# Earlier turning of half the activations, three further weight-chunk homes and a rearranged routing tail in a two-layer trunk kernel

**Profile.** The page is one execution under the profiler, slowest core; times in us unless marked ns, Lnnn a source line. Parts: engine busy times, 40 slices in busy tenths (PEclk is TensorE's granted clock), DMA queues, the critical chain, the costliest instruction groups (busy, mean ns, idle before and its releaser), DMA issues.

```text
span 1949.3 us, 19443 instructions
## 1 busy us (share of the span) xinstructions
PE 1804.7 (93%) x7710; PEld 805.8 (41%) x7710; DVE 484.3 (25%) x1219; ACT 366.6 (19%) x930; POOL 49.5 (3%) x91
## 2 busy tenths in 40 slices
PE   5999999999899998898889999999998999989987
PEld 3555444444433332332255544444444343324322
DVE  1242322444411101101022523224533111101001
ACT  2231322231400100100023222222224010001000
POOL 2100300000000000000000000000000000000000
PEclk8999999999999999999989999999999999999999
DMA  9264412225499999999964453203346999999997
GB/s 376 105 248 174 132 50 63 108 86 225 147 407 430 429 430 430 430 430 430 426 247 180 174 206 101 92 17 108 115 198 240 389 430 425 431 430 429 431 429 307
DMA packets 65533, 532.90 MB, mean 273 GB/s; under 512 B 6752, under 2 KB 6880, under 8 KB 41408
## 3 DMA queue, kind: packets, MB, share of 16 engines
q1 hardware_dynamic: 62320, 527.59, 66.4%
q0 software_dynamic: 3152, 4.47, 0.7%
HBM read 529.16 MB, written 2.88 MB: 273 GB/s over the span
## 4 chain that ended last, share of the span: by engine, by line
PE 73%; DMA 19%; DVE 3%; ACT 3%; issue 1%; SPq 0%; ACTq 0%; DVEq 0%
PE bank L673 66%; DMA ring<-in_w_e 17%; PE bank_pair L673 4%; PE bank L682 4%; DMA ring<-in_w_ada 2%; ACT scr L1739 1%; ACT xn L1649 0%; DVE scr L2084 0%; DVE scr L2257 0%; ACT L1399 0%; ACT xn L1507 0%; DVE scr L2256 0%; DVE x L2369 0%; ACT scr L1725 0%; ACT scr L1727 0%
## 5 line engine op out<-in xcount | busy, mean ns | idle before, releaser
L673 PE MATMUL bank<-ring,scr 128*64 128x512 f32 (+1 forms) x2176 | 535.3, 606 | 51.2 <-DMA ring<-in_w_e 38.6
L673 PE MATMUL bank<-ring,hT 128*128 128x512 f32 (+2 forms) x1376 | 579.3, 573 | 2.3 <-DVE hT L1822 1.1
L673 PEld LDWEIGHTS bank<-ring,hT 128*128 128x128 f32 x1376 | 257.5, 192 | 264.1 <-issue 248.6
L673 PEld LDWEIGHTS bank<-ring,scr 128*64 128x64 f32 (+1 forms) x2176 | 176.2, 144 | 378.9 <-issue 301.0
L673 PE MATMUL bank<-scr 128*64 128x512 f32 (+4 forms) x1608 | 303.6, 545 | 2.2 <-DVE scr L2358 1.1
L673 PEld LDWEIGHTS bank<-scr 128*64 128x64 f32 (+3 forms) x1608 | 107.6, 148 | 185.1 <-issue 183.3
L1737 ACT ACTIVATE scr<-bank 128x512 f32<-128x512 f32 x32 | 19.1, 597 | 697.4 <-PE bank L673 697.4
L2354 DVE TENSOR_TENSOR scr<-scr,bank 128x512 f32<-128x512 f32 x32 | 22.0, 688 | 490.2 <-ACT scr L1737 490.2
L682 PE MATMUL bank<-cst,scr 128*128 128x128 f32 (+1 forms) x506 | 84.3, 287 | 36.4 <-ACT scr L1739 24.9
L682 PEld LDWEIGHTS bank<-cst,scr 128*128 128x128 f32 (+1 forms) x506 | 59.7, 157 | 100.3 <-issue 55.3
L673 PE MATMUL bank<-ring,csw 128*32 128x512 f32 x384 | 50.5, 668 | 25.6 <-DMA ring<-in_w_ada 22.8
(11 more groups left out here) (254 smaller groups left out, 1091.9 us busy)
## 6 DMA issues: line engine op xcount, KB each, us to landing
ring<-in_w_e SPq DMA_DIRECT2D x124, 2048.0 KB, 19.0
scr<-in_w_e SPq DMA_DIRECT2D x64, 2048.0 KB, 19.4
ring<-in_w_ada SPq DMA_DIRECT2D x24, 2048.0 KB, 9.5
ring<-in_w_in SPq DMA_DIRECT2D x20, 2048.0 KB, 9.2
ring<-in_w_out SPq DMA_DIRECT2D x4, 2048.0 KB, 8.6
ring<-in_w_in SPq DMA_DIRECT2D x4, 1552.0 KB, 14.6
ring<-in_w_in SPq DMA_DIRECT2D x4, 1536.0 KB, 11.9
ring<-in_w_br SPq DMA_DIRECT2D x4, 1024.0 KB, 4.8
```

The lines of the kernel that those rows point to most:

```text
L673: ins = pe.matmul(out, lhsT, rhs, start=start, stop=stop, **kw)
```

**Old kernel.**

| | before |
|---|---|
| time, median of 3 runs | 1944.97 us (1942.23 to 1945.27) |
| profiled execution: its time | 1951.08 us |
| profiled execution: span | 1949.3 us |
| TensorE busy | 1804.7 us, 93% |
| VectorE / ScalarE busy | 484.3 us, 25% / 366.6 us, 19% |
| chain that ended last | PE 73%, DMA 19%, DVE 3%, ACT 3%, issue 1% |
| bytes read from HBM | 529.16 MB |

**Reference program.**

```python
for li in range(DEPTH):                       # DEPTH = 2, D_MODEL = 1024
    shift1, scale1, gate1, shift2, scale2, gate2 = silu(c) @ w_ada + b_ada
    h = rmsnorm(x, g_norm1) * (1 + scale1) + shift1
    x = x + gate1 * token_mixers(h)           # w_in, w_br, w_out
    h2 = rmsnorm(x, g_norm2) * (1 + scale2) + shift2
    aff = softmax(h2 @ w_router)
    gval, idx = top_k(aff.T, cap)             # cap 16 (prompt) or 32 (latent) per expert
    xs = h2[idx]
    hid = silu(xs @ w_e1[e]) * (xs @ w_e3[e]) # 1024 x 512, 16 experts
    x = x + gate2 * scatter_add(idx, (hid @ w_e2[e]) * gval)
```

**Change tried.**

1. The turns of chunks 0 to 3 of `xn` leave the rotation and are put, into `banks[4..7]`, ahead of the wait for the last half of `w_ada` 1. Chunks 4 to 7 are turned after `columns(0)`, and the first token tile of `z` waits for each modulated chunk as it comes to it, no longer for all.
2. Three chunks of expert 1's `w_e3` get homes of their own: two in the idle part of `hT`, and one in two halves, in scratch and in `rp`. The load of slot 2 for expert 1 then brings only its fourth chunk. Because of the home in `rp`, the next layer's `rowp` is loaded later.
3. In the routing of the prompt tokens ScalarE copies `affP` before it runs `late_norm(0)`, and zeroes `yo` after the copies of `gP` 0 and a table load; expert 0 waits for `gP` 1 only at its fifth chunk.
4. Matmuls whose results nobody reads (`busy`, and two places in `banks[5]`) are put ahead of TensorE waits: 512 columns once and twice at the start of the second layer, and 256 columns twice and once in each layer's routing.

```diff
--- before.py
+++ after.py
...
     out += [(("row", 0, h), "act") for h in range(2)] + [(("col", 0), "dve")]
-    out += [(("hT", k), "dve" if k % 2 else "act") for k in range(KD)]
+    out += [(("hT", k), "dve" if k % 2 else "act") for k in range(4, KD)]
     out += [(("z", t), "act") for t in range(NT)]
...
+        third = [hT[:, 0:8, :].rearrange("p k t -> p (k t)")[:, i * D:(i + 1) * D] for i in (1, 2)]
+        third_halves = [at(HALF, HALF), rp[:, 0:HALF]]
+
         def chunk(s, k):
...
-        loaded = [sem(f"loaded{i}") for i in range(SLOTS_E + 2)]
+        loaded = [sem(f"loaded{i}") for i in range(SLOTS_E + 3)]
         freed = [sem(f"freed{i}") for i in range(SLOTS_E)]
...
         x_half = lsem("x_half", 1)
+        early = lsem("early_turned", 4)
+        early_act = lsem("early_taken_act", 2)
+        early_dve = lsem("early_taken_dve", 2)
         xn_late = lsem("xn_late", 2)
...
                     w = (w_e1, w_e3, w_e2)[s // 2][li, e, (s % 2) * HALF:(s % 2 + 1) * HALF, :]
+                    if isinstance(e, int) and e == 1 and s == 2:
+                        sp.wait_ge(freed[s], base + before)
+                        sp.dma_start(chunk(s, 3), w.rearrange("(p k) n -> k p n", k=4)[3]).then_inc(loaded[s], 16)
+                        return
                     if not (isinstance(base + before, int) and base + before == 0):
...
+                rows3 = w_e3[li, 1, 0:HALF, :].rearrange("(p k) n -> k p n", k=4)
                 for n in range(3):
                     quarter(n)
+                sp.dma_start(third_halves[1], rows3[2][:, HALF:D]).then_inc(loaded[SLOTS_E + 2], 16)
                 sp.wait_ge(big, now(big, BIG_AT[("gb", 1, 1)] + 1))
...
                 quarter(5)
+                sp.dma_start(third_halves[0], rows3[2][:, 0:HALF]).then_inc(loaded[SLOTS_E + 2], 16)
                 sp.wait_ge(big, now(big, BIG_AT[("gb2",)] + 1))
...
                 quarter(7)
+                for k in range(2):
+                    sp.dma_start(third[k], rows3[k]).then_inc(loaded[SLOTS_E + 2], 16)
                 for e, slots in ((2, (0, 1)), (1, (2, 3, 4, 5)), (2, (2, 3, 4, 5))):
...
-                pool.wait_ge(bo_ready, now(bo_ready, 2))
-                head_rows(li + 1)
                 pool.wait_ge(big_dve, now(big_dve, taken_by(("lgP",))[1]))
...
                 cached(li + 1)
+                head_rows(li + 1)
             li = DEPTH - 1
...
+                def busy(n, cols=512):
+
+                    for _ in range(n):
+                        mm(banks[3][:, 0:cols], ident, cst[:, 0:cols])
+
                 if li:
                     pe.wait_ge(x_final, li * NT)
+                    busy(1)
                 bs = [bank(("row", 0, h)) for h in range(2)]
...
                     for c in range(2):
+                        if v and c:
+                            pe.wait_ge(in_cst0, 16)
+                            pe.wait_ge(xn_ready, now(xn_ready, NT))
+                            for k in range(4):
+                                for t in range(NT):
+                                    turn(banks[4 + k][:, t * P:(t + 1) * P], xn[:, t, k * P:(k + 1) * P],
+                                         signal=early if t == NT - 1 else None)
+                            if li:
+                                busy(2)
                         need(j + c)
...
                 def widths(name):
-                    for k in range(KD):
-                        if k == 0:
-                            pe.wait_ge(xn_ready, now(xn_ready, NT))
+                    for k in range(4, KD):
                         b = bank((name, k))
...
-                def tokens(out, t, j, cols, signal=None, free=False, ks=range(KD)):
+                def tokens(out, t, j, cols, signal=None, free=False, ks=range(KD), ready=None):
                     for k in ks:
+                        if ready is not None:
+                            ready(k)
                         sig = None
...
                 widths("hT")
-                taken(("hT", KD - 2))
-                taken(("hT", KD - 1))
                 need(AT_C)
                 need(AT_C + 1)
+
+                def modulated(k):
+
+                    if k >= 4:
+                        taken(("hT", k))
+                    elif k % 2:
+                        pe.wait_ge(early_dve, now(early_dve, k // 2 + 1))
+                    else:
+                        pe.wait_ge(early_act, now(early_act, k // 2 + 1))
+
                 for t in range(NT):
-                    tokens(bank(("z", t))[:, 0:256], t, AT_C, slice(0, 256), signal=big)
+                    tokens(bank(("z", t))[:, 0:256], t, AT_C, slice(0, 256), signal=big, ready=None if t else modulated)
                 for g in range(4):
...
                 latents_gathered(1)
+                for _ in range(2):
+                    mm(banks[5][:, 0:256], ident, cst[:, 0:256])
                 token_rows(("mkP",), 2, 0, 1)
...
                 mm(b[:, 0:NE], c_("upto"), msk[:, 0, :], signal=big)
+                mm(banks[5][:, 0:256], ident, cst[:, 0:256])
                 pe.wait_ge(xn_late, now(xn_late, 2))
...
                         mm(b[:, k * w:(k + 1) * w], xn[:, 0, cols], Sc[:, 0:n0, :], signal=big if k == 3 else None)
-                for n in range(len(BIG) - 4, len(BIG)):
-                    taken(BIG[n][0])
+                for name in (("mkP",), ("rankP",), ("gP", 0)):
+                    taken(name)
...
                         direct = isinstance(e, int) and e == 0
+                        spread = isinstance(e, int) and e == 1 and s0 == 2
                         for k in range(KD):
                             s = s0 + k // 4
-                            if k % 4 == 0:
+                            if direct and s0 == 0 and k == 4:
+                                taken(("gP", 1))
+                            if spread and k == 0:
+                                arrive(SLOTS_E + 2)
+                            elif k % 4 == 0 or (spread and k == 3):
                                 arrive(s)
                             for h in range(2):
+                                w = chunk(s, k % 4)[:, h * HALF:(h + 1) * HALF]
+                                if spread and k < 2:
+                                    w = third[k][:, h * HALF:(h + 1) * HALF]
+                                elif spread and k == 2:
+                                    w = third_halves[h]
                                 sig = None
...
                                     sig = freed[s] if free_last else last
-                                mm(out[h * 64:(h + 1) * 64, :], XT[:, k, 0:64] if direct else xcur[:, k, :], chunk(s, k % 4)[:, h * HALF:(h + 1) * HALF],
+                                mm(out[h * 64:(h + 1) * 64, :], XT[:, k, 0:64] if direct else xcur[:, k, :], w,
                                    start=k == 0, stop=k == KD - 1, signal=sig)
...
                 A(out_c, in_c, ACT.Identity, bias=modc[:, 2 * which, k, 0:1], scale=gs[:, which, k, 0:1])
-                gave((name, k), A(out_l, in_l, ACT.Identity, bias=modc[:, 2 * which, k, 1:2], scale=gs[:, which, k, 1:2]))
+                ins = A(out_l, in_l, ACT.Identity, bias=modc[:, 2 * which, k, 1:2], scale=gs[:, which, k, 1:2])
+                if k < 4:
+                    ins.then_inc(early_act, 1)
+                else:
+                    gave((name, k), ins)
...
                     for k in range(0, KD, 2):
-                        b = grab((name, k))
+                        if k < 4:
+                            act.wait_ge(early, now(early, k + 1))
+                            b = banks[4 + k]
+                        else:
+                            b = grab((name, k))
                         modulated(name, k, hT[:, k, 0:P], b[:, 0:P], hT[:, k, P:T], b[:, P:T], which)
...
                 A(aff[:, 0, :], aff[:, 0, :], ACT.Exp).then_inc(aff_exp, 1)
-                late_norm(0, st[:, 2, 0:1])
                 b = grab(("affP",))
                 gave(("affP",), A(affT[:, 0:P], b[0:NE, 0:P], ACT.Copy))
+                late_norm(0, st[:, 2, 0:1])
                 XTe = XT[:, :, 0:6 * CE].rearrange("p k (e c) -> p k e c", c=CE)
...
                 ins.then_inc(gl_taken, 1)
-                A(yo, cst[:, 0:HALF], ACT.Copy, scale=0.0).then_inc(yo_ready, 1)
                 b = grab(("gP", 0))
...
                 ahead(ACT.Silu)
+                A(yo, cst[:, 0:HALF], ACT.Copy, scale=0.0).then_inc(yo_ready, 1)
                 act.wait_ge(big_act, now(big_act, nbig[0]))
...
                 for k in range(1, KD, 2):
-                    b = grab((name, k))
+                    if k < 4:
+                        dve.wait_ge(early, now(early, k + 1))
+                        b = banks[4 + k]
+                    else:
+                        b = grab((name, k))
                     V.tensor_scalar(hT[:, k, 0:P], b[:, 0:P], gs[:, which, k, 0:1], modc[:, 2 * which, k, 0:1],
                                     ALU.mult, ALU.add)
```

(8 more changed lines are left out.)

**Effect.** Run time stayed within half a per cent, down by 0.18%.

The changed kernel takes 1941.66 us (median of 20 runs, 1936.53 to 1944.92) against 1944.84 us (20 runs, 1941.32 to 1948.49) before: the ratio is 0.9982, with a 95% interval of 0.9975 to 0.9989. It is faster by 3.2 us. The forecast was 1925.5 us, 19.5 us under the 1944.97 us then known, with a range of 1920 to 1932 us.

A forecast was written before the change was run, and what follows sets the result against it. Bounds: TensorE behind the modulation at a layer's start, the weight stream in the experts' second half. Homes 7.3, routing 3.2, layer starts 6.1 and clock 3.1 us sum to 19.7 us, 1925.3 us; predicted 1925.5 us, between 1920 and 1932 us.

The forecast's parts named there:

- Homes: Expert 1's three chunks (1.57 MB) loaded in routing's idle DMA time: 3.7 us at 430 GB/s, in both layers, 7.3 us.
- has no gap from expert 0's first freed slot on: Experts' weight stream: claimed continuously busy from there, so bytes taken out or earlier resumption move the end one for one.
- Routing: Affinity copy no longer behind the 2.13 us norm, expert 0 not behind a 1.11 us copy: 1.6 us a layer, 3.2 us.
- Layer starts: z starts earlier: 3.7 us in the second layer, some 2.4 us in the first, limited by projection weights; together 6.1 us.
- Unread products: Full TensorE clock at expert 0 and the second layer's start would return 6.3 us; half counted, 3.1 us.

**Why the prediction was right in its direction and wrong in its size.**

**Main cause.** The change gained 3.2 us and not 19.5 because its largest piece, the homes (buffers of their own for three more chunks of expert 1's weights), gained nothing: put alone into the kernel before they gave 1946.6 us against 1944.7, where 7.3 us less were forecast. The weight stream still waited, behind the homes, for buffers that TensorE frees in expert 1. The second cause is TensorE's clock: drops of 1 to 3 us, and the costs of the unread products that were to prevent them, took back most of what the earlier starts gained; this part is read from traces and was not shown by a run of its own. The only part that was timed alone and gained is the routing order: 1942.0 us against 1945.0 (ratio 0.9984, 0.9975 to 0.9993), while the whole change has 0.9982.

**Homes: 7.3 us forecast, none measured. This step failed.** The forecast was that three chunks (1.57 MB) loaded in idle time leave a stream of weights that "has no gap from expert 0's first freed slot on". It had one: the trace before already shows 336, 139 and 336 GB/s at 562 to 568 us, where 430 is full, while the loads wait until expert 1 frees slot 2. The idle 528 to 530 us were read and these were not. The homes hold weights of expert 1 only; once expert 1 has run they are worth nothing, and what can be loaded ahead is again six slots. Put alone into the kernel before, the homes gave 1946.6 us against 1944.7 (ratio 1.0007, 0.9997 to 1.0018) and a dry stream, 66 GB/s at 560 to 562 us. The change without them took 1939.8 us, against 1941.7 with them (ratios to before 0.9970 and 0.9982); with the unread products out as well, the ratios were 0.9980 without homes and 0.9971 with them. So three pairs give losses of about 1.4 and 2.3 us and a gain of 1.8 us, and none comes near 7.3. Refilling the slot that the homes leave free at once, with expert 2's chunks, only moved the pause behind the next slots, and on to 642 to 644 us (344 GB/s), and left the time at 1941.0 us: bytes taken out behind the first dip gained nothing either.

That the stream is tied to TensorE's releases, and not to its bytes, is shown by equal work put on either side. Eight unread products (7 us a layer) added to the changed kernel at the start of expert 1 cost 14.4 us in all; the same ahead of expert 4 cost 3.4 us. In the first layer the start of expert 2 ranges over 9.9 us, but the end of TensorE's first wait for weights follows it at a distance that varies by 1.2 us only, with homes or without:

| kernel | expert 2 starts | first wait ends | distance |
|---|---|---|---|
| before | 571.40 | 726.83 | 155.4 |
| change without homes | 568.99 | 724.34 | 155.4 |
| routing order alone | 568.27 | 723.77 | 155.5 |
| earlier turning and routing order, no homes, no unread products | 565.11 | 721.12 | 156.0 |
| homes alone | 569.65 | 726.07 | 156.4 |
| changed kernel | 567.93 | 724.12 | 156.2 |
| change without unread products | 564.85 | 721.42 | 156.6 |
| change, freed slot refilled at once | 567.28 | 723.25 | 156.0 |
| change, 7 us more in expert 1 | 574.70 | 731.03 | 156.3 |

With 7 us more ahead of expert 4 the chain does not have this wait; the next one ends 187.7 us after expert 2's start, where it ends after 184.6 to 185.8 us in the others.

The times are sums of start and length from lines of the chain such as these of the changed kernel:

```profile
567.93 22.29 PE bank L687 x106
...
702.54 21.58 DMA ring<-in_w_e
```

**A cost that was passed over.** In the table the five kernels with the homes have a mean distance of 156.3 us, the four without 155.6 us. The home in `rp` puts off the load of the next layer's `rowp` from 437.8 us, when the DMA engines are about to fall idle, to 564.9 us, into the full stream; its 397 KB at 430 GB/s are 0.9 us. I read this as the cause. In the second layer, which loads no `rowp` for a next one, the same distance is 155.5 to 156.6 us in five kernels with homes and 155.8 to 156.3 us in three without, which fits; but the spread there is as large as the effect, and the late load was not tried by itself.

**Routing: 1.6 us a layer forecast. The earlier start came as forecast, but the clock often took it back before expert 2.** From the last joint landmark of the mixers (the first group of four matmuls on `bank_pair`) to expert 0's start it took 36.1 and 36.4 us before, 34.5 and 34.5 us with the routing order alone, and 34.8 and 34.9 us in the changed kernel, whose unread products take back 0.3 us. What becomes of it by the start of expert 2 is another matter. From the same landmark to there the traces show:

| kernels | layers | landmark to expert 2 |
|---|---|---|
| old routing order, no unread products | 4 | 81.2 to 81.3 us |
| new routing order, no unread products | 4 of 6 | 81.3 to 81.4 us |
| the same | 2 of 6 | 78.7 us |
| new routing order with unread products | 8 | 77.4 to 79.0 us |

In four of six layers the clock took back all that the order gained: expert 0's two products ran at the low clock for longer (16.7 to 16.8 us against 16.3 to 16.5), and expert 1's group took 23.3 to 23.4 us and not 22.29. The forecast counted routing and clock as separate sums. The kernel with the routing order alone is one of these, with nothing left in its profiled execution in either layer, and yet 3.0 us faster in the median of 11 runs; by which path it gains in its other executions no trace shows.

**Layer starts: 6.1 us forecast. This step was mis-sized: the traces show some 4.4 us, of which the clock takes a part back.** In the second layer z follows its last modulation weights sooner: from the end of expert 15's wait for weights to z it took 41.9 us with the routing order alone and 38.3 us with the earlier turning beside it (neither with unread products), 3.5 us less, where 3.7 was forecast. In the changed kernel itself, with the unread products there, it took 40.8 us, against 43.0 before. In the first layer z starts at 37.8 us and not at 38.8, held by its own weights as forecast, but these land at 37.8 and not at 36.4: 0.9 us, where 2.4 was forecast. What was not forecast is the idle time that this opens: TensorE waits 1.9 to 2.7 us ahead of z where it had waited 1.0 to 1.1, and behind that wait the granted clock often falls to 0.50, as in the changed kernel's first layer:

```profile
38.00:40.00 2.00, 2.00 (x7) 1.70 (x7) 0.00 (x0) 1.16 (x1) 1.95 (x4) 0.69 1.04 408
40.00:42.00 2.00, 2.00 (x6) 1.57 (x5) 0.00 (x0) 0.00 (x0) 2.00 (x4) 0.50 1.05 414
```

The first 192 matmul records from z on take 55.41 us at full clock. They took just that in all six layers of the three kernels without the earlier turning, and 57.00 to 58.28 us in ten of the fourteen layers of the seven with it. So one drop of the clock, 1.7 us, is often paid for a z that starts earlier. The Trainium skill, "TensorE: Matmul & The Clock Gate", section "HAM oscillation — how this bites in real kernels", says that a wait for data inside a loop can throttle the array again, so that the work behind the wait starts at the low clock; these windows agree, with 0.50 behind a wait of 2.63 us, but the second layer of the same kernel kept 1.00 behind a wait of 2.12 us.

**Unread products: 3.1 us forecast, no gain in the times. This step failed by the costs that it put at nothing.** They do hold the clock at expert 0: its first two products take 13.97 us in all ten layers with them, and 15.6 to 16.8 us in the ten without. Behind these products the clock can fall all the same, in the changed kernel to 0.63 and 0.52 at 540 to 544 us, and expert 1's group then takes 23.43 us where it had taken 22.29; this happened in four of eight layers with unread products (the kernel with more work in expert 1 left out) and in four of ten without, so nothing ties it to them. Over these eight layers the stretch from expert 0's start to expert 2's took 42.6 to 44.2 us, mean 43.4; over the ten without them 44.2 to 46.9 us, mean 45.6: 2.2 us a layer are left. Against that stand 0.3 us in each routing, and the second layer's start: there the last modulation rows queue behind turns and unread products (two take 1.88 us) and start 32.7 us after the last expert's wait for weights in the changed kernel, 30.2 to 32.7 us (mean 31.4) in five kernels with them, and 30.2 us with the earlier turning alone. And the longer first group of z stood in nine of ten layers with unread products, but in one of four where the earlier turning stood without them; in the first layer none of them has run by then, so this may be chance. In the times, the change without them took 1939.5 us (ratio 0.9971, 0.9959 to 0.9984), and 1941.7 with them (0.9982, 0.9975 to 0.9989); between the two kernels without homes it is the other way, 1939.4 us without them (0.9980, 0.9968 to 0.9991) and 1939.8 with them (0.9970, 0.9957 to 0.9983). One pair has them cost 2 us, the other gain 2 us by the ratios: what they cost elsewhere is about what they give, and which is larger is not settled.

**What stays open.** The parts do not add up to the microsecond. The routing order alone has 0.9984, the routing order with the earlier turning 0.9980 (0.9968 to 0.9991): how much of the 4.4 us of the layer starts is left in the time can't be told from zero. The drops of the clock, 1 to 3 us each and at other places from trace to trace, are as large as what is sought: the 12 times of the kernel with routing order and earlier turning fall into seven from 1936.0 to 1939.6 us and five from 1943.6 to 1945.8 us, with mean granted clocks of 0.986 to 0.987 and 0.981 to 0.982. The homes (7.3 us), the unread products (3.1) and the layer starts (1.7) make up 12 of the missing 16 us. That the rest went to drops of the clock is not shown.

**What to carry to other kernels.**

A prefetch buffer shortens a stream only if the stream never again waits for a buffer behind it. Look for the last dip of the DMA rate below its full value, and what issue ends it: bytes taken out ahead of that dip were worth nothing here, and TensorE's time ahead of it counted one for one (14 us added, 14.4 us paid), even though the chain of waits stands on DMA further on. Taking bytes out opens new dips, so look again after it. An earlier start of TensorE is worth what the clock leaves of it: compare the same landmark to a point behind the next waits, not to the start alone. Before work is moved to close one wait, ask what wait it opens next to it, and let filler work for the clock stand only where nothing that is ready queues behind it.

**What the runs showed of the hardware.**

- The granted clock is lost at one wait and at another by turns. Held at 1.00 over expert 0's start in the changed kernel, it fell to 0.52 at 542 to 544 us, behind expert 0's two products and a wait of 1.5 us; before, it was 0.50 at the start and 1.00 at that second place. With the routing order alone it was low at both (16.73 and 23.33 us), and in the change without homes at neither (13.97 and 22.29 us).
- A product with weights of 128 columns took 0.89 to 0.94 us for 512 columns of data (7.13 us for eight unread products, 1.88 us for two, at full clock), one with 64 columns of weights 0.44 us (13.95 us for the 32 of an expert's two products, 64 records), where neighbouring matmuls write the two halves of the output partitions. The Trainium skill, "TensorE: Matmul & The Clock Gate", section "Part 3: Packing small matmuls — row/col tiling", says that matmuls with few weight columns can run at the same time when their outputs lie in different column groups; these durations agree, at a factor of 2.0 to 2.1. I had priced the first by the second, and so the added work of two experiments at half of what it was.
- The mean granted clock of an execution goes with its time: 0.990 and 1936.5 us at one end of 20 runs of the same program, 0.984 and 1944.9 us at the other.
